# Expert weights loaded as contraction slices with two neighbouring rows on each partition, in a hybrid attention and mixture-of-experts block

## What was changed

A ring buffer now holds a slice of the contraction for all output columns: 256 rows of gate/up (2048 columns) or 512 rows of down (1024 columns), still 2 MB. Row 2p and row 2p+1 of a block of 256 lie on partition p, so the source is contiguous in runs of 16 KB (gate/up) and 8 KB (down). A block of the contraction is then every second row; to match, the transposes and gathers that prepare activations read with a step of two elements, and the router weights and gains are loaded in the same order. TensorE goes slice by slice over four gate/up banks (now banks 6, 7, 0, 1, of which 6 and 7 are also the gather's) and two down banks. A slice pair is released once after its 16 products, and the last gate/up slice counts each bank. All four SwiGLU blocks follow the last gate/up slice, and both halves of the scatter move to the next job, behind its first and second slices. The number and shape of the expert products and the bytes loaded stay as they are.

```diff
-GU_CHUNKS = 2 * D // CH
-DN_CHUNKS = D // CH
-JOB_CHUNKS = 2 * (GU_CHUNKS + DN_CHUNKS)
+GU_BANKS = 2 * D // CH
+DN_BANKS = D // CH
+ROWS_GU, ROWS_DN = 2, 4
+GU_SLICES, DN_SLICES = KB // ROWS_GU, KB // ROWS_DN
+JOB_CHUNKS = 2 * (GU_SLICES + DN_SLICES)
+
+
+GU_DONE = [s + 1 for s in range(GU_SLICES - 1)] + [GU_SLICES - 1 + GU_BANKS]
+DN_DONE = [GU_DONE[-1] + 1, GU_DONE[-1] + 1 + DN_BANKS]
+SLICE_DONE = GU_DONE + DN_DONE
+JOB_DONE = SLICE_DONE[-1]
...
-        GU = bank[0:2]
+        GU = bank[6:8] + bank[0:2]
...
-        def chunk_rows(m, kk, first):
-
+        def chunk_row(m, r, c0, first):
+
+            cols = slice(c0, c0 + CH)
             if first and RING <= m < RING + EXTRA:
-                return extra[m - RING][kk // 4][:, kk % 4, :]
-            return ring[:, (m if first and m < RING else m - EXTRA) % RING, kk, :]
+                return extra[m - RING][r][:, cols]
+            chunk = ring[:, (m if first and m < RING else m - EXTRA) % RING, :, :].rearrange("p k n -> p (k n)")
+            width = 2 * D if m < 2 * GU_SLICES else D
+            return chunk[:, r * width:(r + 1) * width][:, cols]
+
+        def block_cols(kk):
+
+            return slice(2 * P * (kk // 2) + kk % 2, 2 * P * (kk // 2 + 1), 2)
...
             def load(n, src):
-                sp.dma_start(ring[:, n % RING, :, :], src).then_inc(chunk_in[n % RING], 16)
+                dst = ring[:, n % RING, :, :].rearrange("p k n -> p (k n)").rearrange("p (k n) -> p k n", k=src.shape[1])
+                sp.dma_start(dst, src).then_inc(chunk_in[n % RING], 16)
 
             def job_chunk(pair, m):
 
                 ex = 2 * pair + m % 2
-                if m < 2 * GU_CHUNKS:
-                    w, c0 = w_gu, (m // 2) * CH
-                    cols = 2 * D
+                if m < 2 * GU_SLICES:
+                    w, k0, rows = w_gu, (m // 2) * ROWS_GU, ROWS_GU
                 else:
-                    w, c0 = w_dn, (m // 2 - GU_CHUNKS) * CH
-                    cols = D
-                return w[0, bass.ds(ex, 1), :, c0:c0 + CH].rearrange("a (k p) n -> p (a k) n", p=P)
+                    w, k0, rows = w_dn, (m // 2 - GU_SLICES) * ROWS_DN, ROWS_DN
+                return w[0, bass.ds(ex, 1), k0 * P:(k0 + rows) * P, :].rearrange("a (k p r) n -> p (a k) (r n)", p=P, r=2)
 
             def load_extra(n):
                 src = job_chunk(0, RING + n)
                 for b in range(2):
-                    sp.dma_start(extra[n][b], src[:, 4 * b:4 * b + 4, :]).then_inc(extra_in[n], 16)
+                    sp.dma_start(extra[n][b], src[:, 0, b * 2 * D:(b + 1) * 2 * D]).then_inc(extra_in[n], 16)
...
             for m in range(RING + EXTRA, JOB_CHUNKS):
-                sp.wait_ge(chunks_used, m - EXTRA - RING + 1)
+                sp.wait_ge(slice_done, SLICE_DONE[(m - EXTRA - RING) // 2])
                 load(m - EXTRA, job_chunk(0, m))
 
             def job_loads(job, pair):
                 for m in range(JOB_CHUNKS):
-                    sp.wait_ge(chunks_used, JOB_CHUNKS * job + (m - RING + 1))
+                    done = SLICE_DONE[(m - RING) // 2] if m >= RING else SLICE_DONE[(m - RING) // 2] - JOB_DONE
+                    sp.wait_ge(slice_done, JOB_DONE * job + done)
                     load(m - EXTRA, job_chunk(pair, m))
...
-            pool.dma_start(rw[:, :, :], router_w[0].rearrange("(k p) n -> p k n", p=P)).then_inc(misc_in, 16)
+            pool.dma_start(rw[:, :, :].rearrange("p (j r) n -> p j (r n)", r=2),
+                           router_w[0].rearrange("(j p r) n -> p j (r n)", p=P, r=2)).then_inc(misc_in, 16)
...
-                for d in range(DN_CHUNKS):
-                    act.wait_ge(chunks_used, JOB_CHUNKS * job + 2 * (GU_CHUNKS + d + 1))
-                    nc.scalar.activation(y_sb[:, d * CH:(d + 1) * CH], Y[d][:, :], ACT.Copy).then_inc(y_ready, 1)
+                for d in range(DN_BANKS):
+                    act.wait_ge(slice_done, JOB_DONE * job + JOB_DONE - DN_BANKS + d + 1)
+                    nc.scalar.activation(y_sb[:, d * CH:(d + 1) * CH], Y[d][:, :], ACT.Copy).then_inc(y_ready[d], 1)
...
-            def scatter_out(job, t, d):
-
-                n = 4 * job + (2 if d == 0 else 0) + t
-                dve.wait_ge(scat_mm, n + 1)
-                xs = xres[:, t, d * CH:(d + 1) * CH]
-                nc.vector.tensor_tensor(xs, xs, Z[t][:, :], ALU.add).then_inc(scat_read, 1)
+            def scatter_out(job):
+
+                for d in range(N_OUT):
+                    for t in range(TT):
+                        dve.wait_ge(scat_mm, 4 * job + 2 * d + t + 1)
+                        xs = xres[:, t, d * CH:(d + 1) * CH]
+                        nc.vector.tensor_tensor(xs, xs, Z[t][:, :], ALU.add).then_inc(scat_read, 1)
 
             def job_dve(job, pair):
                 def swiglu(n):
-                    src = GU[n % 2][:, :].rearrange("p (f g) -> p g f", g=2)
-                    dve.wait_ge(chunks_used, JOB_CHUNKS * job + 2 * (n + 1))
+                    src = GU[n][:, :].rearrange("p (f g) -> p g f", g=2)
+                    dve.wait_ge(slice_done, JOB_DONE * job + GU_SLICES + n)
                     nc.vector.tensor_scalar(gate_c[:, n % 2, :], src[:, 0], LIMIT, None, ALU.min).then_inc(gate_ready, 1)
                     nc.vector.tensor_scalar(up_c[:, n % 2, :], src[:, 1], LIMIT, -LIMIT, ALU.min, ALU.max).then_inc(gu_read, 1)
                     dve.wait_ge(gate_ready, 4 * job + n + 1)
                     nc.vector.tensor_tensor(act_sb[:, n % 2, :], prod[:, n % 2, :], sigm[:, n % 2, :],
                                             ALU.mult).then_inc(act_ready, 1)
 
-                swiglu(0)
-                for t in range(TT):
-                    scatter_out(job, t, 1)
+                scatter_out(job)
                 dve.wait_ge(oneh_ready, job + 1)
-
                 w2 = comb[:, :, :, :].rearrange("p t a e -> p t (a e)")[:, :, bass.ds(2 * job, 2)]
                 nc.vector.tensor_tensor(onew[:, :, :].rearrange("p t (a s) -> p t a s", a=2),
                                         oneh[:, :, :].rearrange("p t (a s) -> p t a s", a=2),
                 dve.wait_ge(gather_mm, 2 * job + 2)
                 dve.wait_ge(onew_ready, job + 1)
                 one_hot_of(job + 1).then_inc(oneh_ready, 1)
-                for n in range(1, GU_CHUNKS):
+                dve.wait_ge(slice_done, JOB_DONE * job + 1)
+                select(pair + 1).then_inc(sel_ready, 1)
+                for n in range(GU_BANKS):
                     swiglu(n)
-                select(pair + 1).then_inc(sel_ready, 1)
                 for b in range(2):
                     dve.wait_ge(gather_mm, 2 * job + 2 + b + 1)
                     nc.vector.tensor_tensor(xgT[:, 4 * b:4 * b + 4, :], XG[b][:, :].rearrange("p (b s) -> p b s", b=4),
                                             g2[:, 4 * b:4 * b + 4].unsqueeze(2).to_broadcast([P, 4, P]),
                                             ALU.mult).then_inc(xgT_ready, 1)
-                for t in range(TT):
-                    scatter_out(job, t, 0)
...
-                transposes(TR[t][b], xres[:, t, 4 * b * P:4 * (b + 1) * P], 4).then_inc(x1T_mm, 1)
+                for kk in range(4 * b, 4 * b + 4):
+                    last = nc.tensor.transpose(TR[t][b][:, (kk % 4) * P:(kk % 4 + 1) * P], xres[:, t, block_cols(kk)], ident[:, :])
+                last.then_inc(x1T_mm, 1)
...
-            def gather():
-                for b in range(2):
-                    for kk in range(4 * b, 4 * b + 4):
-                        for t in range(TT):
-                            last = mm(XG[b][:, (kk % 4) * P:(kk % 4 + 1) * P], h2[:, t, kk * P:(kk + 1) * P], oneh[:, t, :],
-                                      t == 0, t == TT - 1)
-                    last.then_inc(gather_mm, 1)
+            def gather_half(b):
+                for kk in range(4 * b, 4 * b + 4):
+                    for t in range(TT):
+                        last = mm(XG[b][:, (kk % 4) * P:(kk % 4 + 1) * P], h2[:, t, block_cols(kk)], oneh[:, t, :],
+                                  t == 0, t == TT - 1)
+                last.then_inc(gather_mm, 1)
...
-            def bias_product(t, d, stop):
-
-                return mm(Z[t][:, :], combT[:, t * P:(t + 1) * P], bdn[:, d * CH:(d + 1) * CH], True, stop)
-
-            def scatter(t, d, first=False):
-
-                mm(Z[t][:, :], onewT[:, t * P:(t + 1) * P], y_sb[:, d * CH:(d + 1) * CH], not first).then_inc(scat_mm, 1)
-
-            def last_scatter(job):
-
-                pe.wait_ge(y_ready, 2 * job)
-                pe.wait_ge(scat_read, 4 * job)
+            def down_bias(d):
+
+                if d == 0:
+                    pe.wait_ge(combT_ready, 1)
+                    pe.wait_ge(bdn_in, 16)
+                else:
+                    pe.wait_ge(scat_read, TT)
                 for t in range(TT):
-                    scatter(t, 1)
-
-            def pair_products(ps, lhsT, m, job, first, bias_is_in):
-
-                chunk_wait(pe, m, job, first)
```

(146 more changed lines are left out.)

## The program it belongs to

```python
def rms_norm(x, g):
    xf = x.astype(jnp.float32)
    y = xf * lax.rsqrt(jnp.mean(xf * xf, axis=-1, keepdims=True) + RMS_EPS)
    return (y * g.astype(jnp.float32)).astype(x.dtype)

def moe_ffn(h, router_w, router_b, w_gate_up, b_gate_up, w_down, b_down):
    B, S, D = h.shape                                  # 1, 256, 1024
    t = h.reshape(B * S, D)
    logits = (t @ router_w + router_b).astype(jnp.float32)
    top_vals, top_idx = lax.top_k(logits, TOP_K)       # 4 of 32
    top_w = jax.nn.softmax(top_vals, axis=-1)
    combine = jnp.sum(jax.nn.one_hot(top_idx, N_EXPERTS, dtype=jnp.float32) * top_w[..., None], axis=1)
    out = jnp.zeros((B * S, D), jnp.float32)
    for e in range(N_EXPERTS):
        gu = t @ w_gate_up[e] + b_gate_up[e]           # w_gate_up[e]: 1024 x 2048 float32
        gate = jnp.minimum(gu[:, ::2], SWIGLU_LIMIT)
        up = jnp.clip(gu[:, 1::2], -SWIGLU_LIMIT, SWIGLU_LIMIT)
        act = (up + 1.0) * gate * jax.nn.sigmoid(gate * SWIGLU_ALPHA)
        y = act @ w_down[e] + b_down[e]                # w_down[e]: 1024 x 1024 float32
        out = out + combine[:, e:e + 1] * y.astype(jnp.float32)
    return out.astype(h.dtype).reshape(B, S, D)

# reference: x of (1, 256, 1024), one layer
    h = rms_norm(x, attn_norm_g)
    # one input projection, differential attention, sliding-window attention, gates
...
    x = x + mix @ w_out
    x = x + moe_ffn(rms_norm(x, ffn_norm_g), router_w, router_b, w_gate_up, b_gate_up, w_down, b_down)
```

## Baseline

| | before |
|---|---|
| median time | 1326.03 us |
| span of the profiled execution | 1321.8 us |
| busy: PE / PE weight load / DVE / ACT / POOL | 85% / 41% / 26% / 18% / 6% of the span |
| expert part | from about 295 us to the end |
| moved by DMA | 448.38 MB, 339 GB/s over the span |

### Its profile

The page is one execution under the profiler, slowest core; times in us unless marked ns, Lnnn a source line. Parts: engine busy times, 40 slices in busy tenths (PEclk is TensorE's granted clock), DMA queues, the critical chain, the costliest instruction groups (busy, mean ns, idle before and its releaser), DMA issues.

```text
span 1321.8 us, 13839 instructions
## 1 busy us (share of the span) xinstructions
PE 1119.8 (85%) x5183; PEld 546.7 (41%) x5183; DVE 346.6 (26%) x783; ACT 239.6 (18%) x501; POOL 73.3 (6%) x129
## 2 busy tenths in 40 slices
PE   5889499789998988888889897979787888888888
PEld 4667388673342423232324242423232323232323
DVE  3587354632111111111111111111111111212121
ACT  4467366510110000000000000000000101010100
POOL 3323230000000000000000000000000000000000
PEclk8999799789999999999999899999999989898999
DMA  9956734487999999999999999999999999999996
GB/s 267 268 185 184 198 106 160 169 317 269 373 387 387 387 387 387 387 387 387 387 387 387 387 387 387 387 387 387 387 387 387 387 387 387 387 387 387 387 387 240
DMA packets 222921, 448.38 MB, mean 339 GB/s; under 512 B 4544, under 2 KB 9712, under 8 KB 222800
## 3 DMA queue, kind: packets, MB, share of 16 engines
q1 hardware_dynamic: 216480, 436.23, 90.1%
q10 hardware_dynamic: 4736, 6.43, 3.1%
q0 software_dynamic: 1680, 5.39, 1.4%
HBM read 440.69 MB, written 7.34 MB: 339 GB/s over the span
## 4 chain that ended last, share of the span: by engine, by line
DMA 40%; PE 40%; SPq 12%; ACT 2%; DVE 2%; issue 2%; POOL 0%; DVEq 0%; POOLq 0%; ACTq 0%
DMA ring<-in_expert_w_gate_up 34%; PE bank L1277 25%; PE bank L1083 13%; SPq L357 12%; DMA ring<-in_w_in 3%; DMA bias_line<-pT 3%; PE bank L1088 1%; ACT e L625 1%; DMA bt<-bias_line 0%; PE bank L1296 0%; ACT r_qb L727 0%; DVE gates L903 0%; ACT ring_r L558 0%; DVE e L841 0%; ACT r_k L713 0%
## 5 line engine op out<-in xcount | busy, mean ns | idle before, releaser
L1277 PE MATMUL bank<-ring,r_k 128*64 128x512 f32 x3040 | 710.4, 621 | 132.9 <-DMA ring<-in_expert_w_gate_up 118.1
L1277 PEld LDWEIGHTS bank<-ring,r_k 128*64 128x64 f32 x3040 | 248.1, 142 | 554.5 <-issue 553.5
L1032 DVE TENSOR_SCALAR gates<-bank 128x256 f32<-128x256 f32 x64 | 27.2, 425 | 642.8 <-PE bank L1277 642.8
L706 ACT ACTIVATE gates<-gates 128x256 f32<-128x256 f32 x64 | 26.7, 416 | 615.4 <-DVE gates L1032 615.4
L1083 PE MATMUL bank<-ring_r,xres_r 128*128 128x512 f32 (+1 forms) x416 | 107.4, 402 | 4.2 <-ACT ring_r L558 3.9
L1026 DVE TENSOR_TENSOR xres<-xres,bank 128x512 f32<-128x512 f32 x66 | 43.8, 684 | 165.3 <-PE bank L1083 165.3
L1083 PEld LDWEIGHTS bank<-ring_r,xres_r 128*128 128x128 f32 x416 | 77.5, 196 | 20.1 <-issue 4.1
L1083 PE MATMUL bank<-r_qb,pT 128*128 128x512 f32 x128 | 63.5, 618 | 11.1 <-ACT r_qb L727 11.1
L774 DVE TENSOR_TENSOR ring_r<-ring,ring_r 128x2048 fp32r<-128x2048 f32 (+1 forms) x30 | 66.2, 2214 | 16.1 <-ACT ring_r L558 16.1
L727 ACT ACTIVATE r_qb<-bank 128x512 f32<-128x512 f32 x32 | 19.1, 597 | 264.4 <-PE bank L1277 264.4
L1083 PE MATMUL bank<-pT,yb 128*128 128x128 f32 x544 | 65.3, 280 | 1.0 <-DVE pT L986 1.0
(11 more groups left out here) (178 smaller groups left out, 589.8 us busy)
## 6 DMA issues: line engine op xcount, KB each, us to landing
ring<-in_expert_w_gate_up SPq DMA_DIRECT2D x126, 2048.0 KB, 19.5
ring<-in_expert_w_down SPq DMA_DIRECT2D x64, 2048.0 KB, 19.5
ring<-in_w_in SPq DMA_DIRECT2D x12, 2048.0 KB, 14.1
bias_line<-pT ACTq DMA_DIRECT2D x2, 3072.0 KB, 38.0
bt<-bias_line POOLq DMA_DIRECT2D x16, 256.0 KB, 3.6
ring<-in_w_out SPq DMA_DIRECT2D x2, 2048.0 KB, 9.5
xres<-in_x SPq DMA_DIRECT2D x4, 512.0 KB, 3.9
ring<-in_w_in SPq DMA_DIRECT2D x1, 1024.0 KB, 5.1
```

The lines of the kernel that those rows point to most:

```text
L706: nc.scalar.activation(sigm[:, n % 2, :], gate_c[:, n % 2, :], ACT.Sigmoid, scale=ALPHA).then_inc(sigm_ready, 1)
L1032: nc.vector.tensor_scalar(gate_c[:, n % 2, :], src[:, 0], LIMIT, None, ALU.min).then_inc(gate_ready, 1)
L1277: last = nc.tensor.matmul(ps[half, :], lhsT[:, kk, half], chunk_rows(m + a, kk, first), start=kk == 0 and not bias_is_in, stop=kk == KB - 1)
```

## Forecast, written ahead of the run

The prediction took the expert weight stream (DMA) as the bound, with TensorE having slack. A faster stream, -79 us, and about 2 us more at the end summed to -77 us: 1248 us, range 1228 to 1300.

## Measured

Change in run time: -6.3%.

The changed kernel takes 1241.13 us (median of four runs, 1240.56 to 1243.68), beside 1324.86 us for the kernel before on the same chip (1322.38 to 1326.69). The ratio is 0.9373, with a 95% interval of 0.9357 to 0.9388: 6.3% faster.

A forecast was written before the change was run, and what follows sets the result against it.

The forecast's parts named there:

- its two main terms: Expert weight stream: a load falls from 5.42 to 4.99 us, times 184 loads, giving -79 us.
- What bounds the stage: Later expert jobs: weights stream in 65.0 us, TensorE needs 54.9, so only the stream's rate sets the time.
- A fixed cost per run: Weight stream: if part of each 2 KB packet's 83 ns is fixed, runs of 8 and 16 KB save most of it.
- The rate: Weight stream after the change: 420 GB/s likeliest instead of 387, 4.99 us a buffer, 59.9 us a job.
- The number of loads: Expert part: 184 of 192 buffers load in the bound stretch, each saving 5.42 - 4.99 us, -79 us in all.
- The order of work: Each expert job: the SwiGLU chain, no longer beside the products, leaves a bubble that the slack of 5 us absorbs.
- The end: After the last down product: both scatter halves follow, the second waiting for VectorE, about 2 us more.
- The other side: Expert part: packets stay at 387 GB/s, slower gather loads and bubbles cost some us, about 1335 us; slower had 0.09.
- The step of two: Gather: activations read with a step of two slow its weight loads while PE idles behind a late release; unsized.

## Review

### Why the prediction was right, with its two main terms mis-sized

**The cause.** The expert part waits for its weight stream, and the stream got faster because its runs in memory got longer. With runs of 16 and 8 KB it carries 426 GB/s, with runs of 2 KB 387. The changed kernel with runs of 2 KB put back, inside the same contiguous blocks and with everything else as changed, took 1327.91 us in its one run; the kernel before, in its old order of work but with long runs, took 1239.25 us. The changed kernel takes 1241.13 and the kernel before 1324.86 us. All of the gain follows the length of the runs.

**What bounds the stage.** The prediction said that DMA is the limit in every later job and TensorE has slack: a job's weights took 65.0 us to stream, TensorE's work 54.9 us. That held. After the change a job streams in 12 x 4.92 = 59.1 us, and TensorE did the first job, whose first eight buffers are there ahead, in 52.1 us (297.26 to 349.38). DMA is still full, and TensorE still waits for weights.

**A fixed cost per run.** The prediction took a part of each 2 KB packet's 83 ns to be fixed, and said that longer runs save most of it. Five kernels bear this out, with 9.3 ns as the fixed part. The expected column is computed with 9.3 ns a run and 27.2 GB/s an engine, both fitted to the first and the last row; the three others were forecast with them, and two of these have a count of runs that wasn't fitted. The row of 1 KB took 1437.7 us, that of 8 and 4 KB (one row of the contraction on each partition) 1257.61 us.

| runs of | runs per engine and load | us a load, expected | us a load, measured | GB/s |
|---|---|---|---|---|
| 2 KB (before) | 64 | fitted | 5.42 | 387 |
| 1 KB | 128 | 6.01 | 6.03 | 348 |
| 2 KB, in one contiguous block | 64 | 5.42 | 5.42 | 387 |
| 8 and 4 KB | 21.3 | 5.02 | 5.02 | 418 |
| 16 and 8 KB (after) | 10.7 | fitted | 4.92 | 426 |

Where the fixed cost arises isn't shown: 9.3 ns a run on each of 16 engines, or 0.58 ns a run in something that all of them share, give the same column. What is excluded is a supply that can give one run each 5.3 ns and no more, as 1024 runs in 5.42 us would have it: with runs of 1 KB one came each 2.9 ns.

16 engines at 27.2 GB/s are 435 GB/s, the rate that this line reaches with no cost per run. The Trainium skill, "DMA: Bandwidth & Descriptors", section "Where 436 GB/s comes from", derives 435.2 GB/s from the 16 ports into SBUF, and the fit agrees. The same section puts the bound for loads from HBM at about 358 GB/s, half of a memory stack's rate for each of two cores, beside a measurement of 425 GB/s; here, with one core running, it was 426 GB/s, and the measurement decides.

**The rate.** The prediction took 420 GB/s, 4.99 us a load, from slices of 0.2 us at 410 to 430 GB/s between 46 and 54 us of the kernel before, where it took larger runs to be mixed in. There were none. That window's packets, and those of 65 to 68 us, where SyncE's queue was alone at work:

```profile
DMA packets 1390, 2.68 MB, mean 335 GB/s; under 512 B 34, under 2 KB 217, under 8 KB 1390
...
DMA packets 595, 1.22 MB, mean 406 GB/s; under 512 B 0, under 2 KB 0, under 8 KB 595
```

The packets hold 1.9 and 2.05 KB on the mean, about as much as those of the steady stream, and still give 406 GB/s for 3 us in a short burst of loads, where the steady stream holds 387. So these slices said nothing of longer runs, and that 420 came near the 426 GB/s measured was in part luck. A load took 4.92 us: 0.50 us were saved instead of 0.43. This term was sized too small, and it is why the gain of 84 us is larger than the forecast 77 (which from 1326.03 us gives 1249 us, and not the 1248 that were said).

**The number of loads.** The prediction multiplied by all 184 loads behind the first eight, which at 0.50 us would have been 92 us. The last wait for weights ended 84 us earlier, as much as 168 loads give. Of the 16 that are missing, four are the down loads of the last job: TensorE's last wait is for that job's last gate/up pair, and these four still stream behind it. The rate from 1195 to 1235 us after the change, 1 us a slice, shows them up to 1221 us, when nobody waits for them any more (the last wait ends at 1202.68); in the kernel before they stream up to 1307 us, behind a wait that ends at 1286.73:

```profile
GB/s 508 410 393 492 360 410 401 418 426 426 418 418 426 434 418 418 418 418 434 418 418 426 426 426 401 180 41 0 0 0 0 0 0 16 0 0 16 0 121 318
```

The rest is the first job. The stretches from 300 to 380 us in the kernel before and after (columns: stretch, its length, busy us of PE, PEld, DVE, ACT, POOL, the granted clock, DMA share, GB/s):

```profile
300.00:340.00 40.00, 39.25 (x193) 15.47 (x190) 9.97 (x23) 3.72 (x10) 0.00 (x0) 1.00 0.87 314
340.00:380.00 40.00, 38.86 (x167) 12.82 (x168) 8.15 (x18) 3.69 (x8) 0.00 (x0) 1.00 1.03 375
```
```profile
300.00:340.00 40.00, 40.00 (x194) 16.23 (x192) 11.47 (x25) 3.25 (x9) 0.00 (x0) 1.00 0.73 290
340.00:380.00 40.00, 39.44 (x172) 12.95 (x170) 5.81 (x13) 2.96 (x5) 0.00 (x0) 1.00 0.98 405
```

The weights wait for TensorE to release buffers there, so the faster stream moves no more: (290 + 405) x 40 us is 27.8 MB after, 27.6 MB before. At 426 GB/s the 27.8 MB need 65 of the 80 us, at 387 GB/s the 27.6 MB need 71. The kernel after thus lost 15 us there and the kernel before 9; by this estimate the 6 us between them are 12 loads' worth, and with the four of the last job that makes 16. The two misses, a rate taken too low and a count taken too high, partly cancelled.

**The order of work.** The prediction expected the SwiGLU chain, now behind the last gate/up slice, to leave a bubble in each job that the slack absorbs. No bubble came to light. From 600 to 1000 us TensorE's products waited for the weights and for ScalarE before the change, and for the weights alone after it. ScalarE's rows before, then the row of the weights after (us in total, times, longest us):

```profile
PE bank L1277 <- ACT r_k L713: 5.6, 6, 0.9
PE bank L1083 <- ACT r_qb L727: 4.1, 6, 0.7
...
PE bank L1298 <- DMA ring<-in_expert_w_gate_up: 36.0, 27, 2.7
```

The waits behind the SwiGLU chain and the down outputs were in the old order, 9.7 us in 400, some 1.6 us a job of 65. TensorE's own time for the first job fell from 54.9 to 52.1 us, at a granted clock of 1.00, that is its upper level of 2.4 GHz, in both. Of that difference 1.9 us are one pair of products: the first job held three pairs of bias and scatter products before and holds two after. None of this shows in the kernel's time, as DMA bounds the stage: the old order with long runs took 1239.25 us, which its interval doesn't set apart from 1241.13.

**The end.** The prediction expected about 2 us more, since both scatter halves now follow the last down product. From the end of the last wait for weights to the end of the span it took 36.1 us instead of 35.1, about 1 us more.

**The other side** of the prediction, 1335 us, was that the memory, not the run, holds the rate at 387 GB/s, and that the step of two and bubbles cost some us. The changed kernel with runs of 1 KB contradicts the first part directly: halving the runs from 2 KB lowered the rate from 387 to 348 GB/s with the same bytes from the same blocks.

**The step of two** costs a little and off the path. A transpose's weight load takes 198 ns with it and 141 without, a gather 3.77 instead of 3.57 us, and the kernel with one row on each partition and no step took 1257.61 us, 16.5 us longer, for its runs are half as long: its last wait for weights ended 16.5 us later, and the rest took 35.8 us instead of 36.1. So the slower gather that the other side named did come, and cost about 0.3 us.

### What to carry to other kernels

Where a stage streams weights at a full DMA share, look at the bytes per packet first: here a run cost 9.3 ns of an engine beside its bytes, 11% of the time of a 2 KB run and 1.5% of a 16 KB one. Cut the weights along the contraction so that a partition gets whole rows, and neighbouring rows where the other operand can be read with a step. Before a forecast multiplies a saving by a count of loads, leave out those that wait for a buffer and not for the stream, and those that nobody waits for at the end. Don't take a stream's rate from slices of 0.2 us in a burst, and look at the packets behind them.

### What the runs showed of the hardware

- The step of two had a price: the weight load of a 128x128 float32 transpose took 198 ns with it and 141 ns without. What TensorE does in that time isn't shown by the traces.
- SyncE's issue of a load of 1024 runs took a median of 0.38 us in the first job and 4.8 us in the steady stream of the same kernel, and 0.33 us after the change. A row of 4.8 us looks like a costly instruction and is a wait for the engines: with runs of 1 KB it rose to 5.79 us along with the drain time of a load.
- Packets of 2 KB ran at 406 GB/s for 3 us in a short burst (65 to 68 us of the kernel before) and at 387 GB/s in the long stream. Why isn't shown.
- In the changed kernel, pieces of 2 KB that lay 4 or 8 KB apart from one partition to the next and neighbouring ones streamed at the same 387 GB/s. The distance made no difference that one run of each resolves (1326.87 and 1327.91 us).
- The DMA share shown by the trace goes above full, 105% with 2 KB runs and 110% with 1 KB runs, against 101% after the change. It adds up the times of packets, so packets of one engine must overlap. The Trainium skill, "DMA: Bandwidth & Descriptors", section "Why small descriptors are slow (HBM only)", names a fixed overhead of about 3 cycles a packet and 32 bytes of descriptor data; the fitted cost of 9.3 ns a run is the figure that holds here, and no run splits it into such parts.
